# Rearranging the end of a dilated-attention stage and the first two MLP units behind it

### What is the reference?

```python
def _dilated_attention_mixer(h, w_qkv, w_out, rel_bias):
    ...
    for g, (window, dil) in enumerate(WINDOW_DILATIONS):   # (128, 1), (512, 4), (2048, 16)
        n_, d_, m_ = _dilated_group(qkv[:, :, 0, g], qkv[:, :, 1, g], qkv[:, :, 2, g],
                                    rb[:, g * ATT_HEADS:(g + 1) * ATT_HEADS], window, dil)
        ...
    m_all = jnp.max(jnp.stack(maxs), axis=0)
    scales = [jnp.exp(m_ - m_all) for m_ in maxs]
    num_sum = sum(n_ * c[..., None] for n_, c in zip(nums, scales))
    den_sum = sum(d_ * c for d_, c in zip(dens, scales))
    o = (num_sum / den_sum[..., None]).astype(h.dtype).reshape(B_, S_, ATT_WIDTH)
    return o @ w_out

    # in the block, for this layer:
    h = h + _dilated_attention_mixer(y, b_w_qkv[j], b_w_out[j], rel_bias)
    y = _rms_norm(h, mlp_norm_g[layer])
    h = h + jnp.square(jax.nn.relu(y @ w_up[layer])) @ w_down[layer]
```

### What does the change do?

- The transposes of the merged outputs of pairs 0, 1 and 2 go from ticks 135, 141 and 143 to ticks 64, 100 and 137. For that pairs 1 and 2 get buffers of their own (`orm`), and the bias tile is split in two, loaded in eight DMAs.
- In the last pair all of the merge is done as soon as its weights are there, at tick 149; the transpose is at tick 151, ahead of part 7, and its split at tick 150 of VectorE.
- The parts 4 to 7 of the projection stay in banks 7, 3, 4 and 5; the last pair's product is accumulated onto them, so VectorE adds them to `h` once, not twice.
- The three weight units of `OUT_UNIT_AT` are prepared at ticks 150 to 152, not 145 to 150. The value sums of the first half of each pair's steps (`SUMS_AT[_d + ...]`) stand one tick later.
- The MLP's first two up units are multiplied side by side per operand tile, into banks 2 and 6, with the norm's matmul behind both.

```diff
                   ("cgu", 8), ("cgout", 8), ("up00", 16), ("down00", 8), ("up01", 16), ("down01", 8),
-                  ("dil", 36), ("dilout", 16), ("up10", 16), ("down10", 8), ("up11", 16), ("down11", 8)]:
+                  ("dil", 36), ("dilout", 12), ("up10", 16), ("down10", 8), ("up11", 16), ("down11", 8)]:
     A0[_name] = NA
...
         _n = 8 * _p + _s
-        LOGITS_AT[_d + 3 * _s], TURN_AT[_d + 3 * _s + 2], SUMS_AT[_d + 3 * _s + 4] = _n, _n, _n
+        LOGITS_AT[_d + 3 * _s], TURN_AT[_d + 3 * _s + 2], SUMS_AT[_d + 3 * _s + 5] = _n, _n, _n
         _n += 4
...
     WEIGHTS_AT[_l + (19 if _p < 3 else 5)] = _p
-OUT_TURN_AT = {135: 0, 141: 1, 143: 2}
-OUT_SPLIT_AT = {136: 0, 142: 1, 143: 2}
+OUT_TURN_AT = {64: 0, 100: 1, 137: 2}
+OUT_SPLIT_AT = {65: 0, 101: 1, 138: 2}
 PART_AT = {TICKS * DIL_UNITS + _m: _m for _m in range(8)}
-OUT_UNIT_AT = {145: 0, 147: 1, 150: 2}
+OUT_UNIT_AT = {150: 0, 151: 1, 152: 2}
+PART_BANKS = {4: 7, 5: 3, 6: 4, 7: 5}
+LAST_PARTS = (0, 1, 4, 5, 2, 6, 3, 7)
+UP_BANKS = (2, 6)
 LAST_TICK = TICKS * DIL_UNITS + KD + 1
...
-    def loop(self, i, step):
+    def loop(self, i, step, start=0):
+        self.n -= start * step
         self.i, self.step, self.first = i, step, self.n
...
             sb("behind_mlp", [P, 36 * T - 3 * NT * 4 * ROW - 23 * T - NT * 32], F32, m)
-            bias = sb("bias", [P, 8, LOGIT], F32, m)
+            with ExitStack() as m2:
+                bias_a = sb("bias_a", [P, 4, LOGIT], F32, m2)
+            orm = sb("orm", [P, 2, 2, T], F32R, m)
+            bias_b = sb("bias_b", [P, 4, LOGIT], F32, m)
             dp = sb("dp", [P, 2, 2, 256], F32, m)
...
-            orr = [oro, dqk[:, 0, 0:2, :], dqk[:, 0, 2:4, :], dqk[:, 1, 0:2, :]]
+            orr = [oro, orm[:, 0, :, :], orm[:, 1, :, :], dqk[:, 1, 0:2, :]]
...
             return (sqk[:, 2 * k, :], sqk[:, 2 * k + 1, :]) if k < 2 else (xhi[:, 4 + k, :], xlo[:, 4 + k, :])
+        def bias_of(p):
+            return (bias_a if p < 2 else bias_b)[:, 2 * (p % 2):2 * (p % 2) + 2, :]
+        def part_bank(m):
+            return bank(PART_BANKS.get(m, (A0["dilout"] + m) % 2))
...
-            def dense(u, a, groups, xs, i=None, us=0, as_=0, tick=None, banks=(0, 1)):
+            def dense(u, a, groups, xs, i=None, us=0, as_=0, tick=None, banks=(0, 1), free=False):
...
                     end = n + 1 == len(flat) or flat[n + 1][0] != g
-                    if first:
+                    if first and not free:
                         acc_wait(a + g - (len(banks) - 2), i, as_)
...
-            def loop(name, turns, nu, groups, xs, made, count, before=None):
+            def loop(name, turns, nu, groups, xs, made, count, before=None, done=0):
...
                 assert nu % SLOTS == 0 and g % 2 == 0
-                dense(u, a, groups[:1], fresh(xs, made, count))
-                if before:
-                    norm(before)
-                dense(u, a + 1, groups[1:], xs)
+                if done:
+                    dense(u, a + done, groups[done:], xs, free=True)
+                else:
+                    dense(u, a, groups[:1], fresh(xs, made, count))
+                    if before:
+                        norm(before)
+                    dense(u, a + 1, groups[1:], xs)
                 with pe.Fori(1, turns, 1) as i:
...
                 for half in range(2):
-                    loop(f"up{layer}{half}", 4, 4, full(4), x_tile, s_x, X0[before], None if half else before)
+                    loop(f"up{layer}{half}", 4, 4, full(4), x_tile, s_x, X0[before], None if half else before,
+                         0 if half or layer == 0 else 2)
                     if layer == 0 and half == 0:
...
                     pe.wait_ge(s_dvs, v)
-                if v == 11:
-                    pe.wait_ge(s_r, R0["dilo"] + 3)
+                if v in (5, 8, 11):
+                    pe.wait_ge(s_r, R0["dilo"] + v // 3)
                 for t in range(NT):
...
                     pe.wait_ge(s_r, R0["dilo"] + 3)
-                acc_wait(A0["dilout"] + m)
+                if m < 4:
+                    acc_wait(A0["dilout"] + m)
+                if m == 4:
+                    pe.wait_ge(s_dvs, 12)
+                if m == 5:
+                    pe.wait_ge(s_dad, STEPS)
+                if m == 6:
+                    pe.wait_ge(s_dsp, STEPS)
                 for k in range(3):
...
                         unit_ready(u)
-                    ins = mm3(pe, bank((A0["dilout"] + m) % 2), w_tile(u % SLOTS, f), out_pair(k), k == 0, k == 2)
+                    ins = mm3(pe, part_bank(m), w_tile(u % SLOTS, f), out_pair(k), k == 0, k == 2 and m < 4)
                     if f == UT - 1:
                         ins.then_inc(s_unit, 1)
-                if m < KD - 1:
+                if m < 4:
                     ins.then_inc(s_dop, 1)
...
                     logits(LOGITS_AT[tick])
+                if tick == TICKS * DIL_UNITS + 7:
+                    pe.wait_ge(s_mrg, 1)
+                    outputs_turned(3, 2)
                 if tick in PART_AT:
...
                     pe.wait_ge(s_pmr, j + 1)
-                    pe.wait_ge(s_dvs, 11)
-                    if j:
-                        pe.wait_ge(s_r, R0["dilo"] + j)
+                    pe.wait_ge(s_dvs, 3 * j + 5)
                     outputs_turned(j, 7)
...
                 attend(tick)
-            pe.wait_ge(s_mrg, 1)
-            outputs_turned(3, 2)
             pe.wait_ge(s_r, R0["up10"])
...
             unit_ready(u)
-            for m in range(KD):
-                acc_wait(A0["dilout"] + KD + m)
-                ins = mm3(pe, bank((A0["dilout"] + m) % 2), w_tile(u % SLOTS, m), out_pair(3), True, True)
-                ins.then_inc(s_dop if m < KD - 1 else s_unit, 1)
+            for m in LAST_PARTS:
+                if m < 4:
+                    acc_wait(A0["dilout"] + 4 + m)
+                ins = mm3(pe, part_bank(m), w_tile(u % SLOTS, m), out_pair(3), m < 4, True)
+                ins.then_inc(s_dop if m != LAST_PARTS[-1] else s_unit, 1)
+            u = U0["up10"]
+            unit_ready(u + 1)
+            for k in range(KD):
+                pe.wait_ge(s_x, X0["dilout"] + k + 1)
+                for j in range(2):
+                    ins = mm3(pe, bank(UP_BANKS[j]), w_tile((u + j) % SLOTS, k), x_tile(k), k == 0, k == KD - 1)
+                    if k == KD - 1:
+                        ins.then_inc(s_unit, 1)
+            norm("dilout")
             mlp(1, "dilout")
...
-                                src = bass.AP(tensor=fdram.tensor, offset=256 * g, ap=[[1, P], [1024, 8], [1, P]])
-                                act.dma_start(bias[:, :, g * P:(g + 1) * P], src).then_inc(s_bld, 16)
+                                for x, b in enumerate((bias_a, bias_b)):
+                                    src = bass.AP(tensor=fdram.tensor, offset=4096 * x + 256 * g, ap=[[1, P], [1024, 4], [1, P]])
+                                    act.dma_start(b[:, :, g * P:(g + 1) * P], src).then_inc(s_bld, 16)
                     elif layer == 0:
...
                     hi(U0["dilout"] + 3)
-                act.wait_ge(s_free, A0["dilout"] + KD + m + 1)
+                act.wait_ge(s_free, A0["dilout"] + 4 + m + 1)
                 x_hi(m, None, G_MLP2 + 1, S0["dilout"] + m)
...
                     k0 = 32 * layer + 16 * half
-                    with dve.Fori(0, 4, 1) as i:
-                        chain.loop(i, 4)
+                    def up_unit(m, acc, i=None):
+                        lo(U0[up] + m, i, 4)
+                        dve.wait_ge(s_unit, at(U0[up] + m + 1, i, 4))
+                        dve.scalar_tensor_tensor(mr[:, m % 2, :], acc, 0.0, rbc[:, :], ALU.max, ALU.mult).then_inc(s_free, 1)
+                        dve.wait_ge(s_ms, at(k0 + m + 1, i, 4))
+                        k = m if i is None else i * 4 + m
+                        split(mh[:, 0, k, :], mh[:, 1, k, :], ms[:, m % 2, :], s_r)
+                    apart = layer == 1 and half == 0
+                    if apart:
                         for m in range(4):
-                            lo(U0[up] + m, i, 4)
-                            dve.wait_ge(s_unit, at(U0[up] + m + 1, i, 4))
-                            dve.scalar_tensor_tensor(mr[:, m % 2, :], bank((A0[up] + m) % 2), 0.0, rbc[:, :], ALU.max,
-                                                     ALU.mult).then_inc(s_free, 1)
-                            dve.wait_ge(s_ms, at(k0 + m + 1, i, 4))
-                            k = i * 4 + m
-                            split(mh[:, 0, k, :], mh[:, 1, k, :], ms[:, m % 2, :], s_r)
+                            up_unit(m, bank(UP_BANKS[m] if m < 2 else (A0[up] + m) % 2))
+                    with dve.Fori(1 if apart else 0, 4, 1) as i:
+                        chain.loop(i, 4, 1 if apart else 0)
+                        for m in range(4):
+                            up_unit(m, bank((A0[up] + m) % 2), i)
                         chain.end(4)
...
                     dve.wait_ge(s_fac, 4)
```

(35 more changed lines are left out.)

### What did one profiled run look like?

One profiled execution on the slowest core, in us unless ns is written; L12 is line 12 of the kernel. 1 busy time (PEld: TensorE's weight loads), 2 busy tenths in 40 slices (PEclk: granted clock), 3 DMA queues, 4 the chain that ended last, 5 costly groups with the idle time before them and its releaser, 6 DMA issues.

```text
span 2043.9 us, 24656 instructions
## 1 busy us (share of the span) xinstructions
PE 1959.1 (96%) x9064; PEld 1605.2 (79%) x9064; DVE 1154.6 (56%) x1458; ACT 660.1 (32%) x872; POOL 173.5 (8%) x168
## 2 busy tenths in 40 slices
PE   6999999999999999799999999999999979999997
PEld 4887887777888888588888888887777758888885
DVE  5675666667766633777653254356666766434533
ACT  5225444334333222432322133223333333222221
POOL 2000111120000000240100000100000020000001
PEclk9999999999999999897999999999999989999998
DMA  4211222133323333231233343222222113323321
GB/s 136 73 62 62 63 70 65 62 94 99 96 92 103 95 106 109 93 93 62 96 98 99 98 129 100 96 93 68 62 80 76 52 42 108 102 93 93 99 96 62
DMA packets 55501, 177.64 MB, mean 87 GB/s; under 512 B 5827, under 2 KB 12115, under 8 KB 55292
## 3 DMA queue, kind: packets, MB, share of 16 engines
q1 hardware_dynamic: 46800, 168.32, 26.0%
q10 hardware_dynamic: 8620, 8.18, 1.4%
HBM read 173.26 MB, written 2.13 MB: 86 GB/s over the span
## 4 chain that ended last, share of the span: by engine, by line
PE 86%; DVE 7%; ACT 2%; issue 2%; POOL 1%; DMA 1%; ACTq 0%; POOLq 0%; DVEq 0%
PE ps L408 28%; PE ps L409 27%; PE ps L410 27%; DVE wlo L1091 1%; PE ps L719 1%; PE ps L748 1%; PE ps L731 1%; POOL ssum L1588 1%; DVE rbc L1102 1%; PE ps L598 1%; PE ps L486 0%; PE ps L749 0%; DVE sspr L1107 0%; PE ps L546 0%; DMA lgb<-lngb 0%
## 5 line engine op out<-in xcount | busy, mean ns | idle before, releaser
L408 PE MATMUL ps<-xhi,whi 128*128 128x512 f32 x1592 | 639.8, 402 | 21.1 <-DVE wlo L1091 12.9
L409 PE MATMUL ps<-xhi,wlo 128*128 128x512 f32 x1592 | 624.3, 392 | 0.0
L410 PE MATMUL ps<-xlo,whi 128*128 128x512 f32 x1592 | 624.1, 392 | 0.0
L1091 DVE TENSOR_TENSOR wlo<-raw,whi 128x1024 fp32r<-128x1024 f32 x317 | 408.4, 1288 | 244.9 <-ACT whi L836 243.6
L836 ACT ACTIVATE whi<-raw 128x1024 fp32r<-128x1024 f32 x317 | 333.6, 1054 | 561.2 <-PE ps L410 490.1
L408 PEld LDWEIGHTS ps<-xhi,whi 128*128 128x128 f32 x1592 | 301.6, 189 | 94.8 <-issue 20.3
L410 PEld LDWEIGHTS ps<-xlo,whi 128*128 128x128 f32 x1592 | 301.3, 189 | 64.5
L409 PEld LDWEIGHTS ps<-xhi,wlo 128*128 128x128 f32 x1592 | 301.8, 190 | 60.5 <-issue 2.2
L408 PE MATMUL ps<-mh,whi 128*128 128x512 f32 x512 | 199.3, 389 | 0.0
L409 PE MATMUL ps<-mh,wlo 128*128 128x512 f32 x512 | 199.2, 389 | 0.0
L410 PE MATMUL ps<-mh,whi 128*128 128x512 f32 x512 | 199.2, 389 | 0.0
(11 more groups left out here) (285 smaller groups left out, 2245.3 us busy)
## 6 DMA issues: line engine op xcount, KB each, us to landing
raw<-wst SPq DMA_DIRECT2D x317, 512.0 KB, 3.5
h<-xT ACTq DMA_DIRECT2D x8, 256.0 KB, 6.2
bias<-bias_rows ACTq DMA_DIRECT2D x4, 512.0 KB, 13.2
out<-h SPq DMA_DIRECT2D x8, 256.0 KB, 2.1
oP<-oB ACTq DMA_DIRECT2D x16, 66.0 KB, 2.4
lgb<-lngb ACTq DMA_DIRECT2D x1, 1024.0 KB, 7.3
wsf<-wsT ACTq DMA_DIRECT2D x1, 512.0 KB, 3.5
bsb<-bs ACTq DMA_DIRECT2D x1, 512.0 KB, 5.3
```

What stands on the lines that cost most here:

```text
L408: pe.matmul(o, w[0], x[0], start=first, stop=False, **kw)
L409: pe.matmul(o, w[1], x[0], start=False, stop=False, **kw)
L410: return pe.matmul(o, w[0], x[1], start=False, stop=done, **kw)
L1091: dve.tensor_tensor(wlo[:, n % SLOTS, :], raw[:, n % 2, :], whi[:, n % SLOTS, :].bitcast(F32), ALU.subtract).then_inc(s_split, 1)
```

### How fast was the old version?

| | |
|---|---|
| median of 3 runs | 2049.28 us (2048.93 to 2051.34) |
| the profiled execution | 2045.61 us, its span 2043.9 us |
| TensorE (PE) busy | 1959.1 us, 96% of the span |
| VectorE (DVE) busy | 1154.6 us, 56% |
| ScalarE (ACT) busy | 660.1 us, 32% |
| GpSimd (POOL) busy | 173.5 us, 8% |
| mean granted TensorE clock | 0.975 of full |
| chain of work that ended last | PE 86%, DVE 7%, ACT 2%, issue 2%, POOL 1% |

### Faster or slower?

Run time went down by 1.2%.

The changed kernel takes 2022.65 us (median of 4 runs, 2022.45 to 2027.51), the kernel before, run beside it, 2050.3 us: ratio 0.9875, interval 0.9861 to 0.9888.

A forecast was written before the change was run, and what follows sets the result against it. The prediction took TensorE to bound the kernel, with some 21 us idle or slow where the change acts. Its terms, 8.5 + 6 + 1.5 = 16 us of gain, gave 2033 us, with a range of 2028 to 2041 us.

The forecast's parts named there:

- some 21 us from 1600 us on: From 1600 us: TensorE's 15.4 us idle plus roughly 5.5 us of slow matmuls, the only place the gain could come from.
- say 1.5 us net: Four pairs' first value sums: one tick later removes 1.29 us waits, up to 3 us, less disturbance by early transposes and splits.
- The deduction for a disturbance: Stage ahead of the tail: early transposes and splits disturb, cutting the later sums' up to 3 us to 1.5 us net.
- The tail, 8.5 us: Last parts start about 8.5 us earlier: weight units moved from last attention steps, merge at once, four additions fewer.
- The two up units side by side, 6 us: MLP's start: both units and norm's matmul done some 2.5 us behind the last tile, not 8.6; about 6 us gained.
- The other way, slower by colliding splits and late weights: Early transposes and splits collide in pairs 1 and 2, late weights hold up MLP's first units: about 2055 us; slower 0.02.

### Why was the prediction too cautious?

The main cause of the outcome: from the stage's first V transposes to the MLP's first units TensorE waited some twenty times, mostly for VectorE, 20.5 us in all, and ran at half clock behind several of those waits. The change leaves 6.4 us of the waits; and the clock that was not granted, summed over windows of 5 us as (1 - clock) x 5, an estimate, falls from 10.3 to 1.7 us. That is 14.1 + 8.6 us, and the profiled span fell by 23.1 us. The prediction had 16 us, and what it missed lies ahead of the tail.

- **The bound, right; where the gain could come from, half right.** TensorE's work hardly changed; the gain is idle time and slow clock. But the prediction said that the gain could only come out of some 21 us from 1600 us on, and priced all of the stage ahead of that with one term.
- **That term is the step that failed.** It was the value sums one tick later, less what the early output transposes and splits disturb: "say 1.5 us net". Measured, the stage up to the last V transposes became 12.3 us shorter (264.30 to 252.00 us). The mechanism of the later sums was right, and its size was wrong. Ahead of each of the four pairs' first sum TensorE waited 1.3 us for VectorE's split of the V tile, 5.2 us in all, and three of them, 3.9 us, lie in the first 225 us; the prediction allowed 3 us at most. And the waits were priced without the clock: two of those three were followed by matmuls at half clock. Windows of 5 us behind the first show 0.82 and 0.84, behind the second 0.98 and 0.67, so by estimate (0.18 + 0.16) x 5 = 1.7 us and (0.02 + 0.33) x 5 = 1.8 us more. With the sums alone later in the kernel before, the stretch up to the last pair's second V transposes took 224.72 us and not 232.86, 8.1 us less; with the sums alone put back in the changed kernel it took 8.0 us more.
- **The deduction for a disturbance was for nothing that the traces show.** With the output transposes late that same stretch is 1.1 us shorter (224.64 against 225.78 us), but TensorE's idle time in it is 1.00 us in both: the 1.1 us are the two transposes themselves, work that only moved there from the last pair's stretch.
- **The early output transposes had no gain in the sum, and gave 5.5 us net.** With them alone put back late in the changed kernel, the last pair's stretch from its second to its last V transposes takes 32.85 us and not 26.22, with waits of 1.7, 1.3 and 1.0 us behind VectorE's splits and a clock of 0.95; less the 1.1 us of moved work that is 5.5 us. Waits of 1.0 and 0.83 us between those transposes stood in the trace of the kernel before. The gain depends on the later sums, and they on it. With the sums alone later, the last pair's stretch grew from 31.44 to 33.03 us, so they gave 6.5 us over both stretches; the transposes then gave the 5.5. The other way round, with the sums put back in the changed kernel, the two stretches took 263.44 us, only 0.9 us less than before: all four waits were there, and the clock fell behind the last pair's, as it did not in the kernel before.
- **The tail, 8.5 us: near in size, in part by luck.** From the last V transposes to the last operand tile it measured 8.0 us (49.81 to 41.86 us). With the weight units alone put back between the attention steps it is 3.0 us longer, with the merge alone put back behind all attention steps and parts 5.9 us. But the 8.5 us were forecast for the start of the last parts, and these began 10.8 us sooner after the V transposes; 2.9 us of that were given back, since VectorE's additions stood behind a weight unit whose load now comes late (a wait of 2.3 us on TensorE, half clock behind it). What the four saved additions and the banks of their own are worth is not shown.
- **The two up units side by side, 6 us: too much.** The third unit did start 6.3 us sooner after the last tile (8.62 to 2.30 us), but the fifth only 3.8 us sooner, because VectorE, still at the reciprocal of 3.35 us and the units' results behind it, let TensorE wait 2.05 us. The stretch behind the last tile gained 3.6 us; with the units alone put in series it is 2.4 us longer. The prediction stopped its sum at the third unit.
- **The other way, slower by colliding splits and late weights:** the early splits add no wait in the first 225 us (TensorE is idle for 1.00 us with them early or late), and the late weights cost the wait of 2.3 us, small beside the gain.

By stretches the sum is 12.3 + 8.0 + 3.6 - 0.7 us, the last for time ahead of the stage's first V transposes: 23.1 us from the unrounded numbers, where the prediction had 1.5 + 8.5 + 6 = 16. The medians differ by 27.65 us, 4.5 us more than the profiled executions: the profiled one of the kernel before, 2045.61 us, is shorter than all four beside the changed kernel (2048.93 to 2051.34 us). Where those runs of before spend the rest no trace shows.

On the half clock: matmuls of 512 columns started every 0.23 us at full clock, and every 0.42 or 0.43 us behind a wait. The Trainium skill, "TensorE: Matmul & The Clock Gate", section "Wait — 56ns, not 53.3ns?", has 215.7 ns and 426.7 ns for the two levels, 2.4 and 1.2 GHz. The trace agrees for the lower level; at the upper one a matmul takes some 0.01 us longer.

### What carries over to other kernels?

Where TensorE bounds a stage, a short wait that comes back in each round is worth its number of times its length, plus what the clock loses behind it: read the granted clock in the windows behind each wait before it is priced. Follow a gain past the first instruction that starts sooner, to the point where the next engine takes over. Price every part of a change in the stretch where it takes something away, not only where it puts something, and price two moves on the same waits together: here the early transposes gave 5.5 us with the later sums, and 0.9 us without them. Before a longer stretch is called disturbed, look whether TensorE's idle time or its own work grew.

### What was not expected of the hardware?

- Waits of 1.28 to 1.34 us between long busy stretches were followed by half clock in some cases and not in others: behind two of four in the kernel before, behind three of four when the sums were put back. A wait of 2.0 us ahead of the fifth up unit was followed by a window at 0.66 with the output transposes late, and by full clock in the changed kernel and with the sums back, the weight units early or the merge late. So the price of one such wait differs by some 1.7 us (0.34 x 5, an estimate).
- VectorE's `xlo` operation (two operands in SBUF) took 0.75 us while GpSimd added nothing and 1.18 us, the last one 1.40 us, while GpSimd added squares. The weight split behind the last one, also with two operands in SBUF, took 2.32 us, where others take 1.22. The addition to `h`, with one operand in PSUM, took 0.68 us in both cases. The Trainium skill, "SBUF — State Buffer", section "SBUF: two separate sides", says that such a VectorE instruction and one of GpSimd that reads SBUF lock each other out for a whole instruction. The trace agrees on which of VectorE's operations are hit. GpSimd's additions took 1.65 us each there and 1.26 and 1.29 us in two places where VectorE was idle, so both sides grew; whether each waited for a whole instruction of the other the spans do not show.
